# Norm scales of a six-step transformer kernel: seven rows loaded once and spread over the partitions by TensorE

## What was changed

The seven rows are loaded once, as 7 partitions of 1024 values, at the head of the load order. For each norm TensorE multiplies a column of the identity, read 128 times over, with the seven rows: the chosen row then stands in all 128 partitions of a PSUM bank, half a row for each bank. The banks are the two of the transposes (for the mixer norm of step 1, the two `y` banks). VectorE's norm reads the scales there, in two instructions of 512 columns instead of one of 1024. One spread serves the final norm of both tiles. The scheduler's list has the new work, with an assumed 1.8 us.

```diff
     def normed(which, x_ready):
-        h = put("DVE", "norm", which, US["norm"], put("ACT", "rms", which, US["rms"], x_ready, table="sqrt"))
+        gain = put("PE", "gain", which, US["gain"])
+        h = put("DVE", "norm", which, US["norm"], gain, put("ACT", "rms", which, US["rms"], x_ready, table="sqrt"))
...
     last = normed("ffn", x)
+    if s == STEPS - 1:
+        put("PE", "gain", "final", US["gain"], last)
...
-    out = [("x", 0, ""), ("gain", 0, "mix"), ("ident", 0, "")]
+    out = [("gain", 0, ""), ("ident", 0, ""), ("x", 0, "")]
     n = 0
     for s in range(STEPS):
-        if s:
-            out.append(("gain", s, "mix"))
...
-            if name == "out1":
-                out.append(("gain", s, "ffn"))
...
+        if key[1] == "gain":
+            both = [closed["tp"].get(use) for use in banks["tp"][-2:]]
+            return None if None in both else max(both)
...
-            def load_gain(s, which):
-                i = norm_order.index((s, which, row := 2 * layer(s) + (which == "ffn")))
-                if i not in gain_loads:
-                    return
-                if i:
-                    sp.wait_ge(h_ready.sem, i)
-                sp.dma_start(gain[:], gains[row:row + 1, :].broadcast_to([P, D])).then_inc(gain_in, 16)
...
-                    load_gain(s, name)
+                    sp.dma_start(gain[0:2 * LAYERS + 1, :], gains).then_inc(gain_in, 16)
...
-            sp.wait_ge(h_ready.sem, len(norm_order))
-            sp.dma_start(gain[:], gains[2 * LAYERS:2 * LAYERS + 1, :].broadcast_to([P, D])).then_inc(gain_in, 16)
...
-            def tp_free(s, name):
-                n = tp_index[s, name]
+            def tp_free(*use):
+                n = tp_index[use]
                 if n >= 2:
-                    pe.wait_ge(tp_copied.sem, n - 1)
+                    last = tp_order[n - 2]
+                    if len(last) == 3:
+                        pe.wait_ge(h_ready.sem, h_ready.count(last[0], last[1]))
+                    else:
+                        pe.wait_ge(tp_copied.sem, tp_copied.count(*last))
+
+            def gain_rows(s, which):
+                if (s, which) == (0, "mix"):
+                    pe.wait_ge(ident_in, 16)
+                    pe.wait_ge(gain_in, 16)
+                row = 2 * LAYERS if which == "final" else 2 * layer(s) + (which == "ffn")
+                one = id_s[0:2 * LAYERS + 1, row:row + 1].broadcast_to([2 * LAYERS + 1, P])
+                for half in range(2):
+                    if (s, which) != (1, "mix"):
+                        tp_free(s, which, half)
+                    mm = nc.tensor.matmul(gain_bank(s, which, half)[:], one,
+                                          gain[0:2 * LAYERS + 1, half * BLK:(half + 1) * BLK], start=True, stop=True)
+                mm.then_inc(gain_done.sem, 1)
...
-                dve.wait_ge(gain_in, 16 * (len(gain_loads) + 1 if which == "final" else gain_of[s, which]))
-                ins = v.scalar_tensor_tensor(h[:, tile(s), :], x[:, tile(s), :], st[:, 2:3], gain[:], ALU.mult, ALU.mult)
+                dve.wait_ge(gain_done.sem, gain_done.count(STEPS - 1 if which == "final" else s, which))
+                for half in range(2):
+                    cols = slice(half * BLK, (half + 1) * BLK)
+                    ins = v.scalar_tensor_tensor(h[:, tile(s), cols], x[:, tile(s), cols], st[:, 2:3],
+                                                 gain_bank(s, which, half)[:], ALU.mult, ALU.mult)
                 return ins
```

More of the change, by code:

```diff
@@ L145 @@
 PARTS_OF_T = 4
-US = {"half": 3.9, "quarter": 2.1, "small": 0.6, "branch": 2.1, "turn": 0.8, "score": 1.2, "av": 1.8, "key": 1.0,
+US = {"half": 3.9, "quarter": 2.1, "small": 0.6, "branch": 2.1, "turn": 0.8, "gain": 1.8, "score": 1.2, "av": 1.8, "key": 1.0,
       "take": 0.65, "rms": 1.6, "norm": 1.6, "sq": 1.3, "root": 0.35, "rope": 2.7, "soft": 1.7, "end": 2.2,
@@ L285, in at @@
         return [x for x in work if x[1][1:3] in names]
-    moved = [("mix", [("rms", "mix"), ("norm", "mix")], ("mm", "qkv1")),
+    moved = [("gain", [("gain", "mix")], ("turn", "mix0")),
+             ("mix", [("rms", "mix"), ("norm", "mix")], ("mm", "qkv1")),
              ("mix_T", [("turn", "mix0"), ("turn", "mix1"), ("copy", "mix0"), ("copy", "mix1")], ("rope", "qk2")),
@@ L411, in bank_opened @@
             return "acc", bank_of_av(s, name)[0]
-        if kind == "turn":
+        if kind == "turn" or kind == "gain" and (s, name) != (1, "mix"):
             return "tp", name
@@ L515, in candidates @@
             s = (LAYERS - 1) * TILES + rows["finals"]
-            if (s, "rms", "final", 0) in done and rows["finals"] < TILES:
+            if (s, "rms", "final", 0) in done and (STEPS - 1, "gain", "final", 0) in done and rows["finals"] < TILES:
                 yield done[s, "rms", "final", 0], 0, ("final", s)
@@ L544, in run @@
             free["SP"] = start + 0.5
-            mb = {"w": 2.097, "kept": 2.097, "keys": 0.262, "gain": 0.524, "x": 0.524, "const": 0.7}.get(what, 0.07)
+            mb = {"w": 2.097, "kept": 2.097, "keys": 0.262, "x": 0.524, "const": 0.7}.get(what, 0.07)
             at = transfer(start + 0.5, mb)
@@ L611, in run @@
                 banks[which[0]].append((key[0], which[1]))
+                if key[1] == "gain":
+                    banks["tp"].append((key[0], which[1]))
             for name in taken_banks(key):
                 closed["acc"][key[0], name] = done[key]
-            if key[1] == "copy":
+            if key[1] == "copy" or key[1] == "norm" and key[2] != "lat":
                 closed["tp"][key[0], key[2]] = done[key]
@@ L765, in build @@
                    "dve": Signal(sem("acc_out_dve"), [(key[0], n) for key in ORDER["DVE"] for n in taken_banks(key)])}
+        gain_done = Signal(sem("gain_done"), events("PE", ("gain",)))
         tp_done = Signal(sem("tp_done"), events("PE", ("turn",)))
@@ L811, in build @@
         acc_index = {k: i for i, k in enumerate(acc_order)}
[L813 to L819, removed]
+        tp_order = []
+        for key in ORDER["PE"]:
+            if key[1] == "turn":
+                tp_order.append((key[0], key[2]))
+            elif key[1] == "gain" and (key[0], key[2]) != (1, "mix"):
+                tp_order += [(key[0], key[2], 0), (key[0], key[2], 1)]
+        tp_index = {e: i for i, e in enumerate(tp_order)}
         sc_index = {e: i for i, e in enumerate(events("PE", ("score", "key")))}
@@ L828, in tp_bank, with gain_bank @@
             return tp[tp_index[s, name] % 2]
+        def gain_bank(s, which, half):
+            if (s, which) == (1, "mix"):
+                return y[half]
+            return tp[tp_index[STEPS - 1 if which == "final" else s, which, half] % 2]
         def sc_bank(s, name):
@@ L989, in turn @@
                 if name[:3] in ("mix", "ffn"):
-                    if s == 0 and name == "mix0":
-                        pe.wait_ge(ident_in, 16)
                     if i == 0:
@@ L1112, in _ @@
                     turn(s, name)
+                elif kind == "gain":
+                    gain_rows(s, name)
                 elif kind == "score":
```

## What the kernel has to compute

```
def rmsnorm(x, gain):
    x32 = x.astype(jnp.float32)
    y = x32 * lax.rsqrt(jnp.mean(x32 * x32, axis=-1, keepdims=True) + RMS_EPS)
    return (y * gain.astype(jnp.float32)).astype(x.dtype)
...
    for i in range(DEPTH):
        h = rmsnorm(x, norm_mix[i])
        ...
        x = x + sliding_window_attention(...)      # or short_gated_conv(...)
        h = rmsnorm(x, norm_ffn[i])
        x = x + peer_ffn(h, peer_w_query[i], peer_sub_keys[i], peer_u[i], peer_v[i])
...
        # inside peer_ffn: 8 heads x 16 experts for each token
        u = jnp.take(expert_u, ic, axis=0)
        a = jnp.einsum('td,thkd->thk', xc, u).astype(jnp.float32)
        w = (gc * jax.nn.gelu(a, approximate=False)).astype(xc.dtype)
        v = jnp.take(expert_v, ic, axis=0)
        return jnp.einsum('thk,thkd->td', w, v)
```

## Where the time went without the edit

| what | value |
|---|---|
| median of 3 runs | 2409.63 us (2407.55 to 2409.93) |
| the profiled execution's own time | 2408.89 us |
| its span in the trace | 2407.1 us |
| TensorE busy | 1816.8 us (75%) |
| VectorE busy | 1695.2 us (70%) |
| ScalarE busy | 765.5 us (32%) |
| GpSimd busy | 958.9 us (40%) |
| moved by DMA | 967.95 MB, mean 402 GB/s |
| gathers' share of the 16 DMA engines' time | 80.7% |
| SyncE queue's share of it | 16.2% |
| chain that ended last | DMA 56%, TensorE 18%, VectorE 12% |

### One profiled run, no edit

The page is one execution under the profiler, slowest core; times in us unless marked ns, Lnnn a source line. Parts: engine busy times, 40 slices in busy tenths (PEclk is TensorE's granted clock), DMA queues, the critical chain, the costliest instruction groups (busy, mean ns, idle before and its releaser), DMA issues.

```text
span 2407.1 us, 19433 instructions
## 1 busy us (share of the span) xinstructions
PE 1816.8 (75%) x5886; PEld 945.6 (39%) x5886; DVE 1695.2 (70%) x3577; ACT 765.5 (32%) x2232; POOL 958.9 (40%) x772
## 2 busy tenths in 40 slices
PE   7867777877788778896767867977777788876555
PEld 3642333633545335563323333642333435422111
DVE  3388876688656887657876575588766855987776
ACT  2123553234113242122322462233325512432222
POOL 0034544434422354323554344324533533455552
PEclk9889888989989899898888998988889989988787
DMA  5399999999999999999999999999999999999996
GB/s 193 146 379 421 421 421 422 423 416 421 422 422 422 398 418 421 423 423 421 407 421 423 424 417 422 422 418 409 417 425 413 418 424 421 397 421 422 421 422 287
DMA packets 127832, 967.95 MB, mean 402 GB/s; under 512 B 14960, under 2 KB 15088, under 8 KB 20336
## 3 DMA queue, kind: packets, MB, share of 16 engines
q0 software_dynamic: 110592, 805.36, 80.7%
q1 hardware_dynamic: 17136, 161.36, 16.2%
HBM read 965.61 MB, written 1.05 MB: 402 GB/s over the span
## 4 chain that ended last, share of the span: by engine, by line
DMA 56%; PE 18%; DVE 12%; issue 5%; ACT 4%; POOL 4%; SPq 0%; ACTq 0%; DVEq 0%; POOLq 0%
DMA ring<-in_uv,idx 56%; PE y L1101 10%; DVE ring L1474 5%; POOL ring L903 4%; PE acc L944 3%; DVE x L1465 2%; PE acc L955 2%; PE y L944 1%; ACT diag L1272 1%; PE tp L1030 1%; ACT wgt L1262 1%; ACT L1259 1%; DMA wbuf<-in_wts 0%; ACT ge L1259 0%; PE acc L1071 0%
## 5 line engine op out<-in xcount | busy, mean ns | idle before, releaser
L1101 PE MATMUL y<-ring,diag 128*128 128x512 f32 x2124 | 1162.1, 693 | 514.3 <-ACT diag L1272 502.4
L903 POOL DMA_INDIRECT ring<-in_uv,idx x768 | 958.7, 1248 | 1417.2 <-PE y L1101 811.3
L1474 DVE CUSTOM_DVE_ANT_0 ring<-ring,h 128x1024 f32<-128x1024 f32 x768 | 927.7, 1221 | 443.5 <-DMA ring<-in_uv,idx 439.1
L1101 PEld LDWEIGHTS y<-ring,diag 128*128 128x128 f32 x2124 | 434.7, 217 | 1138.5 <-ACT diag L1272 678.7
L1259 ACT ACTIVATE ge<-a 128x2 f32<-128x2 f32 x384 | 78.0, 203 | 1343.2 <-DVE a L1474 1339.4
L1465 DVE SCALAR_TENSOR_TENSOR x<-ring,wgt,x 128x1024 f32<-128x1024 f32 x237 | 303.8, 1282 | 99.9 <-ACT wgt L1262 91.4
L955 PEld LDWEIGHTS acc<-fT,wbuf 128*128 128x128 f32 x2176 | 261.3, 198 | 39.9 <-issue 39.6
L955 PE MATMUL acc<-fT,wbuf 128*128 128x128 f32 x2176 | 263.8, 281 | 13.2 <-issue 8.8
L944 PE MATMUL acc<-wbuf,fT 128*128 128x512 f32 (+2 forms) x536 | 240.6, 601 | 5.6 <-DMA wbuf<-in_wts 3.0
L1272 ACT ACTIVATE diag<-id_s,wgt 128x128 f32<-128x128 f32 x531 | 195.3, 397 | 12.0
L1262 ACT ACTIVATE wgt<-ge,gate 128x1 f32<-128x1 f32 x768 | 184.2, 287 | 12.6
(11 more groups left out here) (144 smaller groups left out, 962.4 us busy)
## 6 DMA issues: line engine op xcount, KB each, us to landing
wbuf<-in_wts SPq DMA_DIRECT2D x64, 2048.0 KB
ring<-in_uv,idx POOLq DMA_INDIRECT x768
caches<-in_wts SPq DMA_DIRECT2D x3, 2048.0 KB, 9.8
kbuf<-in_keys SPq DMA_DIRECT2D x24, 256.0 KB
gain<-in_gains SPq DMA_DIRECT2D x11, 512.0 KB
wbuf<-in_wts SPq DMA_DIRECT2D x2, 1664.0 KB
wbuf<-in_wts SPq DMA_DIRECT2D x2, 1280.0 KB
x<-in_x SPq DMA_DIRECT2D x2, 512.0 KB, 11.6
```

The source lines that it names most:

```text
L903: nc.gpsimd.indirect_dma_start(ring[:, n % RING, :], None, uv[layer(s)], bass.IndirectOffsetOnAxis(ap=idx[:, tile(s), k:k + 1], axis=0),). ...
L1101: mm = nc.tensor.matmul(y[half][:], diag[:, (d - 1) % DIAGS, :], ring[:, n % RING, D + half * BLK:D + (half + 1) * BLK], start=(k == y_end ...
L1474: ins = v.tensor_tensor_reduce(u, u, h[:, tile(s), :], 1.0, 0.0, ALU.mult, ALU.add, a[:, c:c + 1])
```

## A guess before measuring

The prediction took DMA engine traffic to bound the kernel: nine loads saving 11.2 us, less about 1 us on the path in the opening and last norm, gave a gain of some 10.5 us and 2399 us, range 2392 to 2407 us.

## Timing with the edit

The kernel needs nearly the same time, 0.44% less.

| | before | after |
|---|---|---|
| median of 5 runs each | 2408.31 us (2407.55 to 2409.93) | 2398.67 us (2397.92 to 2399.75) |
| ratio, 95% interval | | 0.9956 (0.9945 to 0.9967) |
| span of the profiled execution | 2407.1 us | 2396.9 us |
| moved by DMA | 967.95 MB | 962.22 MB |
| TensorE busy | 1816.8 us | 1842.7 us |

What follows compares the result with a forecast made beforehand.

Steps and rivals of the forecast that it cites:

- DMA traffic bounds the kernel: From the third slice to the last but one: DMA engines nine tenths busy or more, about 421 GB/s; fewer bytes, less time.
- nine loads of 0.524 MB are worth 11.2 us at 421 GB/s: Third scale load, at 457.64 us, and all behind it: 4.72 MB removed from the full stretch saves 11.2 us.
- The second of the eleven: Removed scale load issued at 56.69 us in a 193 GB/s slice, where the DMA has room; left out of the gain.
- a spread costs TensorE 1.2 us, 16 us in all: TensorE, fourteen norms' scales, two products each at 601 ns: about 1.2 us a spread, some 16 us in all.
- TensorE would do the spreads while it waits for the norm: TensorE, busy three quarters of the span: the added 16 us falls mostly where it would wait for the norm anyway.
- a norm grows by 0.1 us: VectorE's norm: a 512-column pass with a PSUM operand takes 684 ns against half of 1285 ns, so 0.1 us more.
- opening and end lose about 1 us: Opening's three norms and the last one, on the path to the end: about 1 us with the first loads' changed order.
- the gathers might be paced by the ring slots: Strongest opposing case: TensorE and VectorE give slots back later, nothing is saved, about 2415 us; no separate chance given.

## Looking back

### Why the prediction was right, and where its terms were off

The main cause of the gain is the traffic taken out of the stretch in which the DMA engines are full: nine loads of a scale row to all 128 partitions, 4.72 MB, worth about 11 us. It was measured with and without the spreads (TensorE's copying of a scale row to all partitions) and with the engines' lists of work as they were or as the scheduler made them anew. Each time stands with its ratio to the kernel before, measured beside it:

| median, us (ratio, 95% interval) | scale loads as before | loads left out | difference |
|---|---|---|---|
| no spread, lists of before | 2409.17 (1) | 2397.46 (0.9951, 0.9937 to 0.9964) | 11.7 |
| spreads, lists of after | 2409.57 (1.0001, 0.9992 to 1.0010) | 2398.67 (0.9956, 0.9945 to 0.9967) | 10.9 |
| difference | +0.4 | +1.2 | |

The loads are worth 11 us whichever lists the engines follow; the intervals allow some 2 to 3 us either way. The kernel before itself had medians of 2408.31, 2409.17 and 2408.74 us in three series of runs. So the cost of spreads, new lists and the new order of the first loads together, 0.4 or 1.2 us by the lower line, is not clear of noise.

- That DMA traffic bounds the kernel: right. Between the opening and the end the engines are at nine tenths or more at about 421 GB/s, before and after. With the spreads kept, ten loads put back in the old shape took the time to 2409.57 us, a ratio of 1.0001 (0.9992 to 1.0010) to the kernel before.
- That nine loads of 0.524 MB are worth 11.2 us at 421 GB/s: right, 11.7 and 10.9 us. The second of the eleven, at 57 us in a slice of under 200 GB/s, was counted as free; in the full stretch it would be 1.2 us, too little for these runs to tell. The Trainium skill, "DMA: Bandwidth & Descriptors", section "Where 436 GB/s comes from", puts the fabric's limit at 435 GB/s and HBM's share for one core at about 358. The slices of this kernel, which runs on one core, stand at 421 to 425 GB/s, and of the 962 MB moved 959.87 MB were read from HBM: just below the first figure and well over the second, so here the measurement speaks for the first.
- That a spread costs TensorE 1.2 us, 16 us in all: wrong by a factor of two. A float32 product of 512 columns is two matmul instructions, and the 601 ns that the estimate took for a product is one of them. The trace has 52 instructions for 13 spreads, 32.1 us, 2.5 us each: 1.98 us where the granted clock was 1.00, up to 3.8 us where it was 0.50. The time hardly moved for it: with eleven spreads done twice, 23.5 us more of TensorE, the kernel took 2400.34 us, 1.7 us more. So hardly any of this work sets the end; an engine that is busy for 77% of the span still had room for it.
- That TensorE would do the spreads while it waits for the norm: in the full stretch no norm is seen to wait for a spread (VectorE's norm passes stood idle for 0.6 us in all, none of it put down to TensorE). In the opening it did not hold: the two first spreads took 7.1 us and kept the transposes waiting for 1.6 us behind the norm. Only because this norm was done 1.5 us earlier than before the change did the transposes begin no later, at 10.25 us against 10.29.
- That a norm grows by 0.1 us, from a pass with a PSUM operand at 684 ns: right in sum, but its terms were off. A half takes 744 ns, not 684, and the second half starts before the first has ended: the two take 1.41 us together against 1.285, so 0.12 us. On 14 norms that is 1.7 us of VectorE, of which only those of the opening and the last lie on the path.
- That opening and end lose about 1 us: not settled. The first gather was issued at 130.72 us in place of 130.13, but in the traces of the other kernels with the spreads it came anywhere from 129.71 to 132.08 us. The 0.4 or 1.2 us of everything that was added, by the table, lie within the noise.
- That the gathers might be paced by the ring slots which TensorE and VectorE give back, so that reordered lists or held transpose banks would turn the gain round: no. With lists, spreads and banks of the changed kernel and the old loads put back, the time is that of the kernel before, and extra loads cost time in proportion to their number (27.3 us for ten of 120 partitions, 87.8 us for thirty), as is to be expected where the DMA has no slack.

One part of the opening took longer for another reason. The first products, 48 matmuls, took 23.89 us in place of 22.43, without a wait that the profile names. The records of the single matmuls show it: up to 19.0 us the kernel after has matmuls of 1.06 us and more for 512 columns, and of 0.59 us from then on; in the kernel before the step comes at 16.1 us. It is a step of TensorE's clock (see the last section). The spreads alone don't explain its date: with the same spreads in the opening and the old loads put back it came at 16.4 us.

### What to carry to other kernels

Where the DMA engines stand at their plateau for nearly the whole span, count bytes first: a constant that is loaded again and again to all 128 partitions costs its full size at the plateau's rate, however small it looks beside the gathers, while an engine with idle time can make it from one small copy. Count only the loads in the full stretch, and count a float32 product as the number of matmul instructions that the trace shows for one (here two). When a load is put back as a test, keep its shape, or the test measures the shape.

### What the runs showed of the hardware

A load's cost in the full stretch depends on the partitions it goes to, and not on its bytes alone: nine loads of 128 partitions (512 KB) cost 10.9 us, of partitions 32 to 127 (384 KB) 16.7 us, of partitions 8 to 127 (480 KB) 27.3 us. Their own packets of 4 KB took 163, 215 and 228 ns. The gathers' packets under way beside them took 314, 416 and 436 ns, against 315 at other times. So each of these two loads to fewer partitions slowed the traffic around it as well as itself. Whether the number of partitions matters or which ones they are was not tried apart. Against the run without them a load added 144, 112 and 135 packets, that is 16, 16 and 15 beyond its rows.

The Trainium skill, "DMA: Bandwidth & Descriptors", in the section on why a DMA increments its semaphore by 16, says that such a load goes to the largest number of engines up to 16 that divides its partitions. That gives 16, 16 and 15, and the packet counts agree, if each engine adds one packet. The number of engines alone doesn't explain the cost, as the load of 96 partitions used 16 and was slow. The Trainium skill, "SBUF — State Buffer", section "Door 1: The DMA port swizzle", says that a partition's number fixes the port by which a DMA reaches it. If the engines share out 96 or 120 partitions otherwise than 128, they would meet at ports that a full load keeps apart; this would fit the longer packets of both kinds, but no run here looked at ports or at single engines, so it stays open.

TensorE's two clock levels show in the spreads' passes, which are all alike. The kernel after has these:

| us | granted clock | four passes together, us | a pass behind the first, ns |
|---|---|---|---|
| 393.8 to 395.8 | 1.00 (2.4 GHz) | 1.98 | 587 |
| 500.9 to 504.7 | 0.50 (1.2 GHz) | 3.78 | 1056 |
| 3.1 to 6.9 | no record | 3.77 | 1056 |

The records of the clock begin at 19.0 us here and at 16.1 us in the kernel before; ahead of them the profile prints 1.00 for want of a record. By their 1056 ns the passes of the opening ran at the lower level. Before the rise at 19.0 us TensorE had been busy since 3.13 us but for 0.7 us; in the kernel before it had been idle up to 10.29 us, and the rise came at 16.1 us. So the same spread took 3.77 us in the opening and 1.98 us at the full clock.
